# Recurrent gates on four 64x64 tiles of TensorE, with the input's channel halves exchanged, and another order of roots and layer norm

## The diff under test

The weights of a gate lie packed as 64x64 blocks, without zeros and without the memset that wrote them. Each product becomes two quarter products, one per head, each on a 64x64 tile of the array at a given row and column. For the input gate (`g` = 1) the two heads' weights lie at exchanged halves of the partitions, and the product reads `xswap`, a copy of the convolved input with its channel halves exchanged, which two DMAs per block write. Four quarter products on four tiles, into four banks, follow each other. ScalarE takes the gates out by segments first, makes the roots before the fillers' Gelu and splits the weights of `u` after the first four gates; VectorE does statistics and normalisation of `v` tiles 0 to 2 after the sum of block 0 and of 3 to 5 after that of block 1.

```diff
--- before.py
+++ after.py
@@ -99,7 +99,7 @@
             return ring[:, s, :].rearrange("p (k n) -> p k n", k=KD)
 
         early = ring[:, 5, :]
-        wbd = early[:, 0:2048]
+        wbd = early[:, 0:1024]
         w_s = early[:, 2048:3072].rearrange("p (h s) -> p h s", h=NH)
         ln_g = early[:, 3072:3584]
         ln_b = early[:, 3584:4096]
@@ -123,6 +123,7 @@
         gr = regN[:, 0:C4 * NTOK].rearrange("p (c t) -> p c t", c=C4)
         lru = [regR[:, j * NTOK:(j + 1) * NTOK] for j in range(5)]
         xc = regX[:, :].rearrange("p (c t) -> p c t", c=C4)
+        xswap = [early[:, 1024:1024 + NTOK], regN[:, 4608:4608 + NTOK], regN[:, 5376:5376 + NTOK], early[:, 1024:1024 + NTOK]]
         g_row, ones_row = regX[0:1, D:2 * D], regX[0:1, 0:P]
         xr_prompt = regR[:, P:P + C4 * NPROMPT].rearrange("p (c t) -> p c t", c=C4)
 
@@ -239,6 +240,7 @@
         sumsq_done, rstd_done, norm_done = sem("sumsq_done"), sem("rstd_done"), sem("norm_done")
         ln_var, ln_rstd, v_ready = sem("ln_var"), sem("ln_rstd"), sem("v_ready")
         zeroed = sem("zeroed")
+        swapped = [sem(f"swapped{c}") for c in range(C4)]
         wr_scaled, wr_padded, fold_ready = sem("wr_scaled"), sem("wr_padded"), sem("fold_ready")
         halves_ready, exp_lam, decay_ready = sem("halves_ready"), sem("exp_lam"), sem("decay_ready")
         rec_exp, rec_m2, rec_mult = sem("rec_exp"), sem("rec_m2"), sem("rec_mult")
@@ -288,7 +290,7 @@
         fillers = [["v0", "v1", "v2", "v3"], ["v4", "v5", "u0", "u1"], ["u2", "u3", "u4", "u5"],
                    [f"mix{hh}" for hh in range(NH)] + gates_right]
         for c in range(C4):
-            groups += [(f"gate{c}{d}{g}{s}", "act") for d in range(2) for g in range(2) for s in range(2)]
+            groups += [(f"gate{c}{d}{g}{s}", "act") for s in range(2) for d in range(2) for g in range(2)]
             groups += [(x, "dve" if x[:3] == "mix" else "act") for x in fillers[c]]
         ys_order = [(c, s) for s in range(2) for c in range(C4)]
         groups += [(f"ysT{c}{s}", "dve") for c, s in ys_order]
@@ -474,12 +476,11 @@
                         sp.dma_start(slot3(0)[:, 4 * half:4 * half + 4, :], w_in[4 * half * P:4 * (half + 1) * P, 0:DR].rearrange("(k p) n -> p k n", p=P)).then_inc(landed, 16)
                 sp.dma_start(h[:, i, :], token_rows(x_prompt, x_sample, i)).then_inc(x_in[i], 16)
 
-            sp.wait_ge(consts, 1)
             for g, src in enumerate((lru_w_a, lru_w_x)):
                 for d in range(2):
                     for half in range(2):
-                        lo = half * HD
-                        dst = wbd[lo:lo + HD, (d * 2 + g) * C4 * P:(d * 2 + g + 1) * C4 * P].rearrange("i (c j) -> i c j", c=C4)[:, :, lo:lo + HD]
+                        lo = (half if g == 0 else 1 - half) * HD
+                        dst = wbd[lo:lo + HD, (d * 2 + g) * C4 * HD:(d * 2 + g + 1) * C4 * HD].rearrange("i (c j) -> i c j", c=C4)
                         sp.dma_start(dst, src[d].rearrange("(c s) i j -> s i c j", s=2)[half]).then_inc(wbd_in, 16)
             sp.dma_start(w_s, sgu_w_s.rearrange("h t s -> t h s")).then_inc(ws_in, 16)
             load_in(2, 3 * DR)
@@ -490,8 +491,18 @@
             sp.dma_start(wr[:, :, NG:NG + NE], w_router_expert.rearrange("(k p) n -> p k n", p=P)).then_inc(wr_in, 16)
             sp.dma_start(br[:, 0:NG], b_router_group[0].partition_broadcast(P)).then_inc(wr_in, 16)
             sp.dma_start(br[:, NG:], b_router_expert[0].partition_broadcast(P)).then_inc(wr_in, 16)
+            def swap_halves(c):
+                sp.wait_ge(prompt_convolved, c + 1)
+                wait_drained(sp, f"xr{c}1")
+                for lo in (0, HD):
+                    sp.dma_start(xswap[c][lo:lo + HD, :], xc[HD - lo:P - lo, c, :]).then_inc(swapped[c], 16)
+
+            for c in range(C4 - 1):
+                swap_halves(c)
             wait_full(sp, f"xr{C4 - 1}1")
             load_in(1, DR)
+            wait_full(sp, "gate0111")
+            swap_halves(C4 - 1)
 
             sp.wait_ge(zeros_set, 1)
             more_rows = y_dram[NE * CAP:, :]
@@ -577,10 +588,9 @@
             nc.gpsimd.memset(nhalf, -0.5).then_inc(half_set, 1)
             nc.gpsimd.memset(ones_row, 1.0).then_inc(ones_set, 1)
             nc.gpsimd.memset(zeros[:], 0.0).then_inc(zeros_set, 1)
-            nc.gpsimd.memset(wbd, 0.0).then_inc(consts, 1)
             nc.gpsimd.memset(ident[:], 0.0).then_inc(consts, 1)
             nc.gpsimd.memset(tri[:], 1.0).then_inc(consts, 1)
-            pool.wait_ge(consts, 3)
+            pool.wait_ge(consts, 2)
             nc.gpsimd.affine_select(out=ident[:], in_=ident[:], compare_op=ALU.not_equal, fill=1.0, base=0,
                                     pattern=[[-1, P]], channel_multiplier=1).then_inc(consts, 1)
 
@@ -604,7 +614,7 @@
             nc.gpsimd.iota(iota4[:], pattern=[[1, 4]], base=-4, channel_multiplier=0,
                            allow_small_or_imprecise_dtypes=True).then_inc(consts, 1)
             ch = Chain(pool, pool_seq)
-            pool.wait_ge(consts, 14)
+            pool.wait_ge(consts, 13)
             pool.wait_ge(half_set, 1)
             pool.wait_ge(table_ready, 1)
 
@@ -732,7 +742,7 @@
             pe.wait_ge(g_row_in, 16)
             for j in range(2):
                 nc.tensor.matmul(bank[6 + j][:, :], ones_row, g_row[:, j * 512:(j + 1) * 512], start=True, stop=True).then_inc(g_spread, 1)
-            pe.wait_ge(consts, 14)
+            pe.wait_ge(consts, 13)
 
             def transposes(name, parts):
 
@@ -800,6 +810,30 @@
             pe.wait_ge(ws_in, 16)
             for j in range(2):
                 transposes(f"wsT{j}", [(w_s[:, 4 * j + a, :], P) for a in range(4)])
+
+            def gate_quarter(c, d, s, g, rows):
+
+                t0, n = SEGS[s]
+                cols = rows if g == 0 else HD - rows
+                w = wbd[rows:rows + HD, ((d * 2 + g) * C4 + c) * HD:((d * 2 + g) * C4 + c + 1) * HD]
+                x = (xc[:, c, :] if g == 0 else xswap[c])[rows:rows + HD, t0:t0 + n]
+                return nc.tensor.matmul(ps(f"gate{c}{d}{g}{s}")[cols:cols + HD, 0:n], w, x, start=True, stop=True, tile_position=(rows, cols))
+
+            def gate_products(c):
+
+
+                for step in range(4):
+                    s, low, high = step % 2, step // 2, 1 - step // 2
+                    if step < 2:
+                        for d in range(2):
+                            for g in range(2):
+                                wait_bank(pe, f"gate{c}{d}{g}{s}")
+                    gate_quarter(c, low, s, 0, 0)
+                    gate_quarter(c, high, s, 0, HD)
+                    gate_quarter(c, low, s, 1, 0)
+                    q = gate_quarter(c, high, s, 1, HD)
+                    if step >= 2:
+                        q.then_inc(filled, 4)
 
             def filler(name):
                 if name[0] in "vu":
@@ -822,12 +856,8 @@
                 pe.wait_ge(prompt_convolved, c + 1)
                 if c == 0:
                     pe.wait_ge(wbd_in, 16 * 8)
-                for d in range(2):
-                    for g in range(2):
-                        w = wbd[:, ((d * 2 + g) * C4 + c) * P:((d * 2 + g) * C4 + c + 1) * P]
-                        for s, (t0, n) in enumerate(SEGS):
-                            name = f"gate{c}{d}{g}{s}"
-                            product(name, ps(name)[:, 0:n], [(w, xc[:, c, t0:t0 + n])])
+                pe.wait_ge(swapped[c], 32)
+                gate_products(c)
                 for name in fillers[c]:
                     filler(name)
             for c, s in ys_order:
@@ -1219,7 +1249,6 @@
             for j in range(2):
                 name = f"wsT{j}"
                 drain(name, wsT[:, 4 * j:4 * j + 4, :], view=ps(name)[:, :].rearrange("p (h t) -> p h t", h=4))
-            split_high(act, "u")
 
             def fill(name):
                 if name[0] == "v":
@@ -1238,26 +1267,25 @@
                     act.wait_ge(prompt_convolved, C4)
                 else:
                     act.wait_ge(rec_sum, c)
-                for d in range(2):
-                    col = d * C4 + c
-                    for g, dst in enumerate((TR[d], TI[d])):
-                        for s, (t0, n) in enumerate(SEGS):
+                for s, (t0, n) in enumerate(SEGS):
+                    for d in range(2):
+                        col = d * C4 + c
+                        for g, dst in enumerate((TR[d], TI[d])):
                             drain(f"gate{c}{d}{g}{s}", dst[:, t0:t0 + n], ACT.Tanh, scale=0.5, bias=hb[:, g * 8 + col:g * 8 + col + 1])
+                    if c == s == 0:
+                        split_high(act, "u")
                 for d in range(2):
                     col = d * C4 + c
                     act.wait_ge(act_drained, drain_count[f"gate{c}{d}01"])
                     nc.scalar.activation(A0[d], TR[d], ACT.Exp, scale=c4[:, col:col + 1], bias=c4[:, col:col + 1]).then_inc(rec_exp, 1)
```

(23 more changed lines are left out.)

## The computation

```python
D_REC, N_REC_HEADS, REC_HEAD = 512, 8, 64

def rg_lru_direction(x, w_a, b_a, w_x, b_x, lam, reverse):
    xh = x.reshape(bsz, s, N_REC_HEADS, REC_HEAD)
    r = sigmoid(einsum('bshi,hij->bshj', xh, w_a).reshape(bsz, s, D_REC) + b_a)
    i = sigmoid(einsum('bshi,hij->bshj', xh, w_x).reshape(bsz, s, D_REC) + b_x)
    log_a = -LRU_C * r * softplus(-lam)
    a = exp(log_a)
    mult = sqrt(-expm1(2.0 * log_a))
    _, h = associative_scan(_lru_combine, (a, mult * (i * x)), axis=1, reverse=reverse)
    return h

def spatial_gating_group(u, v, ln_g, ln_b, w_s, b_s):
    vn = layer_norm(v, ln_g, ln_b).reshape(bsz, s // 128, 128, 8, 64)
    mixed = einsum('hts,bnshc->bnthc', w_s, vn) + b_s.T[:, :, None]
    return u * mixed.reshape(bsz, s, 512)
```

## Baseline

| what | value |
|---|---|
| time, median of 3 runs | 746.85 us (746.73 to 749.08) |
| profiled execution, its time | 748.87 us |
| its span | 747.1 us |
| PE busy | 716.4 us (96%) |
| PEld busy (weight loads) | 618.8 us (83%) |
| DVE busy | 420.5 us (56%) |
| ACT busy | 325.3 us (44%) |
| POOL busy | 138.4 us (19%) |
| chain that ended last | PE 91%, DVE 4%, issue 2%, ACT 2% |
| the gates' share of that chain (with the mixing products, L750) | 4% |
| granted TensorE clock, mean | 0.992 |

### Profiler output for the unedited kernel

One profiled execution on the slowest core, in us unless ns is written; L12 is line 12 of the kernel. 1 busy time (PEld: TensorE's weight loads), 2 busy tenths in 40 slices (PEclk: granted clock), 3 DMA queues, 4 the chain that ended last, 5 costly groups with the idle time before them and its releaser, 6 DMA issues.

```text
span 747.1 us, 12108 instructions
## 1 busy us (share of the span) xinstructions
PE 716.4 (96%) x4436; PEld 618.8 (83%) x4437; DVE 420.5 (56%) x730; ACT 325.3 (44%) x599; POOL 138.4 (19%) x171
## 2 busy tenths in 40 slices
PE   5999999999999977999999999999999999989996
PEld 4987787788788747989988988999999999848885
DVE  5767986894754487324452342444454344467664
ACT  6508659672402244324341331444444334476243
POOL 4475204241001011000000000000000000035320
PEclk9999999999999998999999999999999999999998
DMA  9809924402315188778996595799999999463212
GB/s 315 283 1 312 274 69 154 170 1 73 124 63 217 59 289 292 249 263 309 373 359 239 212 373 190 290 338 352 360 339 335 327 337 367 156 206 128 101 41 85
DMA packets 78162, 168.59 MB, mean 226 GB/s; under 512 B 7581, under 2 KB 19305, under 8 KB 78122
## 3 DMA queue, kind: packets, MB, share of 16 engines
q1 hardware_dynamic: 70128, 141.53, 53.5%
q0 software_dynamic: 4448, 14.62, 6.1%
q10 hardware_dynamic: 3546, 11.91, 4.1%
HBM read 143.99 MB, written 24.05 MB: 225 GB/s over the span
## 4 chain that ended last, share of the span: by engine, by line
PE 91%; DVE 4%; issue 2%; ACT 2%; POOL 0%; ACTq 0%; DMA 0%; POOLq 0%; DVEq 0%
PE bank L762 34%; PE bank L991 33%; PE bank L1000 4%; PE bank L1002 4%; PE bank L1001 4%; PE bank L750 4%; PE bank L742 2%; PE bank L969 2%; PE bank L911 1%; PE bank L1012 1%; PE bank L1009 1%; DVE ring_r L1896 1%; DVE regN L1501 1%; DVE regX_r L1625 1%; PE bank L734 1%
## 5 line engine op out<-in xcount | busy, mean ns | idle before, releaser
L762 PE MATMUL bank<-ring_r,regT_r 128*128 128x512 f32 (+1 forms) x648 | 162.0, 385 | 0.0
L762 PEld LDWEIGHTS bank<-ring_r,regT_r 128*128 128x128 f32 x648 | 117.8, 188 | 24.6 <-issue 2.0
L991 PE MATMUL bank<-regT,ring 128*128 128x128 f32 (+1 forms) x1024 | 126.4, 285 | 3.5 <-issue 3.5
L991 PEld LDWEIGHTS bank<-regT,ring 128*128 128x128 f32 x1024 | 124.4, 195 | 6.0 <-issue 5.7
L991 PE MATMUL bank<-regN,ring 128*128 128x128 f32 (+1 forms) x1024 | 123.2, 281 | 0.2 <-issue 0.2
L991 PEld LDWEIGHTS bank<-regN,ring 128*128 128x128 f32 x1024 | 122.1, 191 | 1.3 <-issue 0.6
L660 POOL DMA_INDIRECT regT<-n_scratch,idsi x15 | 13.8, 920 | 296.6 <-PEq L958 203.4
L762 PE MATMUL bank<-regT_r,ring_r 128*128 128x256 f32 (+1 forms) x256 | 66.3, 348 | 2.2 <-POOL ring_r L625 2.2
L1830 DVE TENSOR_TENSOR regR<-regR,bank 128x256 f32<-128x256 f32 x32 | 13.5, 421 | 93.1 <-ACT regR L1331 92.7
L1331 ACT ACTIVATE regR<-bank 128x320 f32<-128x320 f32 x32 | 13.8, 431 | 96.5 <-PE bank L991 96.5
L762 PEld LDWEIGHTS bank<-regT_r,ring_r 128*128 128x128 f32 x256 | 46.3, 200 | 7.6 <-DVE h_r L1507 2.4
(11 more groups left out here) (325 smaller groups left out, 1228.4 us busy)
## 6 DMA issues: line engine op xcount, KB each, us to landing
ring<-in_w_exp_down SPq DMA_DIRECT2D x16, 2048.0 KB, 15.8
ring<-in_w_exp_gate SPq DMA_DIRECT2D x16, 2048.0 KB, 9.2
ring<-in_w_exp_up SPq DMA_DIRECT2D x16, 2048.0 KB, 16.6
ring<-in_w_in SPq DMA_DIRECT2D x3, 2048.0 KB, 10.3
y_scratch<-zeros SPq DMA_DIRECT2D x4, 1408.0 KB, 12.6
y_scratch<-regN ACTq DMA_DIRECT2D x11, 384.0 KB
h<-in_x_sample SPq DMA_DIRECT2D x8, 512.0 KB, 9.7
y_scratch<-zeros SPq DMA_DIRECT2D x4, 1024.0 KB, 11.5
```

What stands on the lines that cost most here:

```text
L762: q = nc.tensor.matmul(out, a[i], b[j], start=(k == n == 0), stop=(k == len(terms) - 1 and n == 2))
L991: q = nc.tensor.matmul(bank[b][:, col:col + n], slot3(s)[:, k, f * P:(f + 1) * P], moe["xT", par][:, k, 0:n], start=(k == 0), stop=(k == K ...
```

## On the chip

New time over old: 0.9958, so close to no change.

| what | before | after |
|---|---|---|
| time, median of 9 runs each, side by side | 747.64 us (746.46 to 749.08) | 744.35 us (743.15 to 745.84) |
| ratio, 95% interval | | 0.9958 (0.9947 to 0.9969) |
| span of the profiled execution | 747.1 us | 744.0 us |

The kernel is 0.42% faster, 3.3 us by the medians and 3.1 us by the ratio. About 8 us less were forecast, so the direction was right and the gain less than half of the forecast. In the kernel after, the gates' products are on L820 (`gate_quarter`), the other products on L772 and L760.

What follows compares the result with a forecast made beforehand. TensorE was taken to bound 57 to 181 us without gaps. Gates of 20.6 us would save 5.3 to 10.3 us, 8 us chosen, with about 1 us lost at VectorE: 739.5 us, range 735.5 to 745.0.

Steps and rivals of the forecast that it cites:

- four tiles work side by side: Recurrent gates on TensorE: with four tiles together a block takes 2.58 us instead of 5.16 us, 10.3 us less in all.
- 2.7 of 4: Overlap shown by 16 column-tile instructions, 0.64 us against 1.72 us one by one; gate block 3.8 us, gain 5.3 us.
- The slower outcome that the forecast named: Gates: row tiles don't run side by side, each quarter product costs a full one, 20.6 us more, 767.5 us; slower 0.09.
- the chosen 8 us: Gain in the gates, expected between 5.3 us at the column tiles' efficiency and 10.3 us at full overlap.
- VectorE's hold on block 3: VectorE's sum for block 2, ending 2.2 us after block 3's gates began, must come forward; about 1 us lost.
- nothing else stands in the way: All four gate blocks shrink to 2.58 us; only VectorE was named as able to hold back the gain; later there is room.
- the new order of roots and layer norm helps VectorE to follow: It drops one table load per block and takes statistics out of the scans' way; VectorE follows, about 1 us lost.
- the exchange by DMA costs nothing on the path: The exchange of halves lies in a quiet time before the gates, 0 us on the path.

## Review

### Why the prediction was right in direction and too large

**The cause of the measured outcome.** The gates' work on TensorE halved, which is worth 10.3 us at most (half of four times 5.16 us). In the profiles only 3.8 us of it arrived, 88.29 us instead of 92.06 us between the end of the projections and the end of the mixing products, and the run times give 3.1 to 3.3 us (ratio 0.9958, 0.9947 to 0.9969). Most of the rest, 4.7 us, went into waits for PSUM banks that VectorE and ScalarE had not emptied: 1.84 us in block 0, 1.79 us behind block 3, and 0.36 us in each of blocks 1 to 3. The forecast had set about 1 us for them. That is the step that failed.

**That four tiles work side by side: right, and better than the traces before showed.** The forecast took 2.7 of 4 from router products on column tiles as the lower end and chose a value between that and 4. Its 2.7 sets a busy time of 0.64 us, which holds the tail of the last instruction, against the pace of the gates; the chain gives the same 16 instructions 0.57 us, which is 3.0 of 4. In the kernel after, four instructions on four tiles begin together (82.88 and 82.89 us), and those on one tile follow each other at 0.43 to 0.45 us for 512 columns, where full products take 0.43 us (5.16 us for 16 instructions of mean 384 columns). So inside a block the overlap is complete. The Trainium skill, page "TensorEngine Tiling (Array Packing)", section "Key Properties", says that different tiles can load weights and multiply in parallel. By that rule, this case's trace agrees, with those starts. The slower outcome that the forecast named, quarter products one after another, did not come.

Something is lost where tiles and full products meet. In block 1 the way from the last full product ahead (81.71 us) to the second filler behind (85.76 us) is 4.05 us, where the products' own pace and the wait for a bank would give 3.63 us (0.23, 2.58, 0.46 and 0.36 us; an estimate). Over four blocks, the fillers and the mixing products this comes to 1.9 us. It lies at the crossings, since the gaps are there: 0.57 us from the last tile instruction (84.62 us) to the first full product (85.19 us), where its columns take 0.43 us. No run isolates its cause. Without any wait the gates would have given about 8.4 us (10.3 less 1.9 us, an estimate), so the chosen 8 us was near, by a choice between two ends and not by a reason.

**That VectorE's hold on block 3 costs about 1 us: mis-sized.** It cost 1.8 us: TensorE waited 1.79 us for ScalarE, which waited for the sum of the scans of block 2. The forecast saw that this sum had to come forward, but it priced neither what slows the scans nor what they would meet. GpSimd splits weights at that time, four instructions in 12.04 us, and beside it VectorE's last product, scans and sum took 12.07 us, against 3.70 us when the same split was done by VectorE afterwards. With that one move the kernel took 742.64 us instead of 744.35 us (ratio to before 0.9930), and the wait was gone. The same move in the kernel before gave VectorE its short times as well (two scans in 1.81 us instead of 3.89 us) and changed nothing (1.0001), because TensorE was the bound there. So the slowed scans are not new; the shorter gates made them count. The Trainium skill, page "SBUF — State Buffer", section "Who interferes with whom", says that a VectorE instruction with two inputs in SBUF contends with a GpSimd instruction that reads SBUF. By that rule, this case's trace agrees, with 3.10 us against 0.93 us for one product of 128x768.

**That nothing else stands in the way: wrong, and the larger miss.** Block 0 was taken to shrink like the others. Its second step needs the bank of the last projection, from which VectorE convolves in four steps. Before, that bank was the one of the sixth gate product, about 3.0 us into the block by the columns ahead of it (an estimate), and VectorE let go of it 2.3 us in. Now the second of four steps asks for four banks at once, about 0.5 us into the block, and TensorE stood there for 1.84 us. Both the halved products and the order of the quarter products bring that request forward; no run tells the two apart. With two of the four convolution steps left out for that product, the kernel took 742.01 us (ratio 0.9925), and together with the moved split 741.12 us (0.9907): the stretch went 88.29, 86.71 and 84.89 us, so the two waits add up. Leaving out steps also changed values and perhaps which experts take the tokens, which can hide about 1 us in these totals, but not in the stretch, which lies ahead of the experts. Each of the other blocks further began its second step about 0.36 us late (in block 1 at 82.88 us instead of 82.52 us, since instructions of 256 columns on one tile follow each other at 0.21 us), as ScalarE's Gelu was still emptying the bank of the last filler. The Trainium skill, page "TensorEngine Tiling (Array Packing)", section "PSUM Bottleneck", warns that tiling speeds up TensorE but not the emptying of PSUM, which may become the bottleneck. By that rule the runs agree for block 0 (1.84 us) and for the last fillers (three times 0.36 us); the 1.79 us are a wait for a bank too, but ScalarE could not begin to empty it before the sum of block 2.

**That the new order of roots and layer norm helps VectorE to follow: wrong as a reason.** With the tiles and the old order the kernel took 744.20 us (ratio 0.9962), with both 744.35 us (0.9958), and with the order alone 747.68 us (0.9997). It does drop one table load of 1.28 us in block 2 and brings the roots and scans forward, but the second direction's scans then meet GpSimd's split in full (6.04 us instead of 1.81 us), where the old order had two steps ahead of the roots and the first direction's scans slowed (3.88 us). Whether the order would count with the split out of the way was not run.

**That the exchange by DMA costs nothing on the path: right.** None of TensorE's waits in the gates is for it. The memset of the zeros, which the change also drops, brought nothing either: the first projection began at 15.42 us before and at 15.34 us after.

**The sum.** From 10.3 us: 4.7 us lost in waits for banks (1.84, 1.79 and three times 0.36 us) and 1.9 us where tiles and full products meet. 3.8 us remain. By parts of the path the same loss is 2.2 us at block 0 (4.80 less 2.58), 2.3 us at block 3, 1.1 us at blocks 1 and 2, 0.9 us in fillers and mixing products. The forecast's own sum does not close by a little: 8 us less the 1 us lost, from 746.85 us, gives 739.9 us, and it said 739.5 us.

### What to carry to other kernels

A bound that fills a stretch without a gap hides every slower partner beside it. Before pricing a shorter engine, take each bank or buffer that its work reuses, move its arrival forward by the saving, and look up when its present holder is emptied, the first block of the stretch included, since that one meets what came before. Look also at what runs on GpSimd during VectorE's critical steps: such an overlap is free only while something else is slower.

### What the runs showed of the hardware

Four 64x64 tiles in float32 overlapped completely inside a block of products: instructions of 512 columns followed each other on one tile at 0.43 to 0.45 us, as full products do at 0.43 us, though the two instructions of one product share a tile. Entering and leaving the tiles cost about 0.4 us together in block 1 (4.05 us where 3.63 us would do). Beside a GpSimd subtraction of 128x1024 values, VectorE's scans took up to 3.3 times their time (6.04 against 1.81 us), while the four subtractions took 12.04 us, and the same four on VectorE itself took 4.62 us.
